# The third block of the first feed-forward by seven block products, and the state-space tables in the fourth block

## The chip, the cores and the metric

One core of a Trainium2 chip runs one launch of the kernel. The metric is device microseconds of that launch; the median of three runs of the kernel before is 1286.58 us (1286.36 to 1287.77). All data are float32; a product of float32 accuracy is made of three passes over rounded halves (`fp32r`): high by high, high by low, low by high.

The engines that matter here: TensorE (PE) multiplies, with operands in the on-chip memory SBUF and sums in PSUM; VectorE (DVE) and ScalarE (ACT) work element by element; GpSimd (POOL) does so too; SyncE (SP) only issues transfers (DMA). They run side by side, each through its own list of instructions, and wait for each other by semaphores.

## The reference, cut to what matters

A trunk of two layers for 576 tokens, a prompt of 512 and 64 sample tokens, with 1024 features. Layer 0 mixes with an mLSTM, layer 1 with a grouped complex state-space layer (S5); after each comes a feed-forward with 4096 hidden features.

```python
def sq_relu_mlp(x, w_up, w_down):
    h = jnp.square(jax.nn.relu(jnp.einsum('bld,df->blf', x, w_up)))
    return jnp.einsum('blf,fd->bld', h, w_down)

def s5_mixer(x, lam_re, lam_im, log_dt, b_re, b_im, c_re, c_im, d_skip, w_glu, h0_re, h0_im):
    ...
    a_re, a_im = mag * jnp.cos(li * dt), mag * jnp.sin(li * dt)
    ...
    bu_re = jnp.einsum('blgc,gpc->blgp', u, bb_re)
    ...   # h_t = a h_(t-1) + bu_t, complex, by an associative scan over time
    y = (jnp.einsum('gcp,blgp->blgc', c_re.astype(f32), h_re)
         - jnp.einsum('gcp,blgp->blgc', c_im.astype(f32), h_im) + ...)

for layer in range(2):
    x = x + mixer(rms_norm(x, norm_mix_g[layer]))
    x = x + sq_relu_mlp(rms_norm(x, norm_ffn_g[layer]), ffn_w_up[layer], ffn_w_down[layer])
```

The change touches the first feed-forward (layer 0) and, beside it, the tables that the state-space layer (layer 1) needs and that depend on weights alone.

## The kernel before, in words

Activations lie transposed: `x[:, k]` holds features 128k to 128k+127 on the partitions and the 576 tokens along them. A weight slab is 1024 by 128; its product (`product`, L444) is 8 k steps of 3 passes of two matmuls over 288 tokens. A slab comes by DMA to `raw`; ScalarE writes its rounded half `whi` (`split_hi`, L431), VectorE the rest `wlo` (`split_lo`, L438). Both have two buffers, so the slab after next is split as soon as a product is done, while TensorE makes the next one.

A feed-forward is cut into four blocks of 1024 hidden features: 8 up slabs, then a down product that adds the block's part to `x`. Blocks come in two kinds. In `block_pe`, `block_act`, `block_dve` (L2501, L1352, L2000) the down product is made of pairs of slabs; each pair is taken as a 2 by 2 matrix of blocks and made with seven block products instead of eight (`quad_product`, L2486): 84 matmuls a pair instead of 96, for sums of weight blocks (`sum_1` to `sum_4`) and of hidden blocks (`hidden_sums`) on VectorE. In `plain_pe`, `plain_act`, `plain_dve` (L2462, L1281, L1896) the down product is 8 plain slabs. Before the change blocks 0 and 1 of the first feed-forward and all four of the second are of the first kind, blocks 2 and 3 of the first of the second kind.

For an up slab in `plain_dve` VectorE does three things: `tbuf` (the rectified product times the row scale `R`), `wlo` of the slab after next, and `hid_lo` (what the rounded square `hid_hi` of ScalarE leaves over). For a down slab it adds the product to `x` (`add_down`, L1884), writes a scaled copy `unat` for the state-space layer (L1922), and splits `wlo`.

GpSimd makes the tables beside the plain blocks, in this order (L926 to L1008): `EC`, `ES`, cosines and sines for 64 time steps, by doubling, with six `cmul` of 1 to 32 steps; `PW`, the powers of the state's factor; `bb`, the input factors; `CA`, output factors times powers, in eight eighths of six instructions; `gains(0)`; the block form `bblk` of `bb`; `gains(1)`, `gains(2)`. `cmul` (L915) is six instructions: two products, a difference, two products, a sum, each step of which waits for the one before (`own.link`). TensorE transposes `gains` (`gains_turn`, L2450) and makes the taps of the state-space layer out of `bblk` and `CA` (`taps`, L2433) between the down slabs of block 3. GpSimd then sums the squares of `x` (`square_sums`, L512), and TensorE adds the last of them up (L2616) right after the last down slab; the state-space layer starts with that.

What stands in a row on each engine is written out by hand in the code; no scheduler reorders it. `UP`, `PLAIN` and `BEHIND` (L55 to L57) number the slabs, and the semaphore counts follow from them.

Of the kernel before, what the change touches and what calls it, by code (L numbers as in the profile page):

```python
# [56 lines left out]
BEHIND = (UP[1], PLAIN[0], UP[3], UP[4], UP[5])  # L57

# [51 lines left out]
def layer(b):  # L110
    return (0, b) if b < 2 else (1, b - 2)
# [15 lines left out]
def build(nc, x_prompt, x_sample, st_C, st_n, st_m, st_re, st_im, g_mix, g_ffn, g_fin, w_in, b_i, b_f,  # L127
# [16 lines left out]
    with ctx:  # L144
# [78 lines left out]
        with ExitStack() as s5_mem:  # L223
# [22 lines left out]
            with ExitStack() as s5_run:  # L246
# [6 lines left out]
                R2 = sb("R2", [P, COLS], stack=s5_run)  # L253
                taps0 = sb("taps0", [P, 16, P], stack=s5_run)
# [25 lines left out]
        gains_by = (cT[:].rearrange("p r (q j) c -> p r q (j c)", q=4), GS[:])  # L280
# [64 lines left out]
        def sems(names):  # L345
# [24 lines left out]
        (gate_pe, gate_act, am_ready, q4_clear_v_read, q4_ready, m_ready, dec_rhs, tk_pe, ex_ready) = sems(  # L370
            "gate_pe gate_act am_ready q4_clear_v_read q4_ready m_ready dec_rhs tk_pe ex_ready")
# [15 lines left out]
        (bb_done, pool_pre, taps_done, kt_act, taps_set, taps_out, h0_act) = sems(  # L387
            "bb_done pool_pre taps_done kt_act taps_set taps_out h0_act")
# [15 lines left out]
        q4_clear = v_read = q4_clear_v_read  # L404

# [80 lines left out]

        X_SLABS = {1: (I_OUT, 1), 2: (I_FFN[0] + 40, 1), 3: (I_GLU + 1, 2)}

        def wait_x(eng, stage, q, j=0):

            if stage == 4:
                eng.wait_ge(x_added, PRODUCTS * (20 + q // 2) + 6 + q % 2)
# [46 lines left out]

        OFF = [0, 512, 1024, 896]  # L540
# [3 lines left out]
        def _(sp):  # L544
# [131 lines left out]
            def plain_loads():  # L676
                for e in range(8):
                    load_up(PLAIN[0] + e, slab_up[0][:, :, 2 * D + e * P:2 * D + (e + 1) * P])
                sp.wait_ge(w_ready, split_no(PLAIN[0] + 1))
                sp.wait_ge(hid_ready, HID0[0] + 24)  # L680
                s5_loads()
                for f in (2, 3):
                    up, down = PLAIN[f - 2], PLAIN[f - 2] + 8
                    if f == 3:
                        with sp.Fori(0, 4) as j:
                            for q in range(2):
                                load_slab(sp, up + q, j, slab_up[0][:, :, bass.ds((f * D + q * P) + j * (2 * P), P)])
                        for q in range(2):
                            load_slab(sp, down + q, 0, slab_down[0][:, f, :, q * P:(q + 1) * P])
                        continue  # L690
                    with sp.Fori(0, 4) as j:
                        for q in range(2):
                            load_slab(sp, down + q, j, slab_down[0][:, f, :, bass.ds(q * P + j * (2 * P), P)])
# [15 lines left out]
            for b in range(2):  # L709
                block_loads(b)  # L710
# [17 lines left out]
            for k in range(KT):  # L728
                if k < 6:
                    load_slab(sp, I_FFN[0] + 42 + k, 0, slab_down[0][:, FF - 1, :, (k + 2) * P:(k + 3) * P])  # L730
# [65 lines left out]
            for b in range(2, 6):  # L796
                block_loads(b)
# [11 lines left out]
        def _(pool):  # L809
# [116 lines left out]
            pool.wait_ge(slab_done, pair_product(7, 7))  # L926
            pool.wait_ge(w_ready, split_no(PLAIN[0] + 1))
            one = lambda n, w: s5s[:, n, :].unsqueeze(2).to_broadcast([P, GP, w])

            nc.gpsimd.tensor_copy(EC[:, :, 0], s5s[:, COS8, :])  # L930
            own.link(nc.gpsimd.tensor_copy(ES[:, :, 0], s5s[:, SIN8, :]))
            n = 1
            while n < SP:
                step = [t[:, :, n - 1:n].to_broadcast([P, GP, n]) for t in (EC, ES)]
                tmp = [CT[:, i * GP * 32:i * GP * 32 + GP * n].rearrange("p (g c) -> p g c", c=n) for i in range(2)]
                cmul(EC[:, :, n:2 * n], ES[:, :, n:2 * n], (EC[:, :, 0:n], ES[:, :, 0:n]), step, tmp)
                n *= 2
# [10 lines left out]
            own.link(nc.gpsimd.tensor_scalar(PW[:, 2], PW[:, 1], -1.0, None, ALU.mult))  # L948
# [11 lines left out]
            for k in range(KT):  # L960
# [30 lines left out]

            gains(0, braw_row.rearrange("p (q c) -> p q c", q=4))
            pool.wait_ge(slab_done, product_no(PLAIN[1] + 7))
# [5 lines left out]
            last.then_inc(bb_done, 1)  # L999
            pool.wait_ge(bb_done, 1)  # L1000

            pool.wait_ge(hid_ready, HID0[1] - KT)
# [38 lines left out]
        def _(act):  # L1041
# [239 lines left out]
            def plain_act():  # L1281
                for f in (2, 3):
                    up, down = PLAIN[f - 2], PLAIN[f - 2] + 8
                    with act.Fori(0, 4) as j:
                        for q in range(2):
                            up_act(up + q, j, 8 * f + q + 2 * j)
                            nc.scalar.activation(tile(hid_hi, q + 2 * j), qbuf[:], ACT.Copy).then_inc(hhi_done, 1)
# [1416 lines left out]
```

## Time and profile before

| | |
|---|---|
| median of three runs | 1286.58 us |
| the profiled execution | 1288.25 us, span 1286.5 us |
| TensorE busy | 1257.9 us (98%) |
| VectorE busy | 892.3 us (69%) |
| ScalarE busy | 537.5 us (42%) |
| GpSimd busy | 345.5 us (27%) |
| TensorE in the chain that ended last | 86% |
| mean granted clock of TensorE | 0.998 |

The span is the profiled stretch of one execution; the rest of its time lies around it. The chain is followed back from the last instruction, at each step to what released it. Instructions are named by output and inputs. A duration can contain a wait, so a long one is not always work.

### The profile page before, as it was taken

Reading aid. Unit: us, or ns where it says so; the run is one execution under the profiler, and the core shown is the slowest. Engines: PE = TensorE matmul, PEld = TensorE weight load, DVE = VectorE, ACT = ScalarE, POOL = GpSimd, SP = SyncE. Lnnn points to the kernel's source line nnn. Section 1 sums busy time; section 2 is a strip of 40 time slices with the busy share of each in tenths; the row PEclk is TensorE's granted clock in tenths of the full one; section 3 lists DMA queues with packets and bytes.
Section 4 is the critical chain, followed back from the end, with each engine's and each line's share of the span. In section 5 each row is a group of like instructions: output and inputs, shape, how many; then the busy total and the mean of one; then the engine's idle time right before and its main releaser. Section 6 shows DMA issues by size and latency. Waiting matters only on the chain.

```text
span 1286.5 us, 24611 instructions
## 1 busy us (share of the span) xinstructions
PE 1257.9 (98%) x10060; PEld 1223.2 (95%) x10060; DVE 892.3 (69%) x1320; ACT 537.5 (42%) x834; POOL 345.5 (27%) x353
## 2 busy tenths in 40 slices
PE   8999999999999999999999999999999999999997
PEld 7999997799999999999999888999999999999997
DVE  4778857867786686754775696334885785785785
ACT  6434465432552552431442244223643543543553
POOL 1000036525000001999998661121000000000011
PEclk9999999999999999999999999999999999999999
DMA  7233224223223222332225995223223223223212
GB/s 190 67 99 98 67 77 104 76 66 115 66 96 101 65 98 67 81 107 82 82 76 132 185 158 149 83 83 112 82 70 111 82 70 111 82 71 111 82 66 74
DMA packets 208737, 122.07 MB, mean 95 GB/s; under 512 B 34704, under 2 KB 204360, under 8 KB 208656
## 3 DMA queue, kind: packets, MB, share of 16 engines
q1 hardware_dynamic: 205680, 119.70, 34.4%
q10 hardware_dynamic: 2976, 1.25, 0.7%
q8 instruction: 55, 0.90, 0.3%
q14 instruction: 26, 0.21, 0.1%
HBM read 110.18 MB, written 10.75 MB: 94 GB/s over the span
## 4 chain that ended last, share of the span: by engine, by line
PE 86%; DVE 6%; ACT 3%; issue 2%; DMA 1%; POOL 1%; SPq 0%; ACTq 0%; DVEq 0%; POOLq 0%
PE ps L457 54%; PE ps L2489 20%; PE ps L2256 5%; DVE wlo L441 1%; PE ps L2603 1%; DVE x L1974 1%; DMA U<-d_y 1%; PE ps L2372 1%; PE ps L2574 1%; PE ps L2459 1%; DVE Htok L1858 1%; PE ps L2591 1%; DMA xtok<-in_x_sample 0%; PE ps L2580 0%; ACT qkvo L1215 0%
## 5 line engine op out<-in xcount | busy, mean ns | idle before, releaser
L457 PE MATMUL ps<-xg_hi,whi 128*128 128x288 f32 x1232 | 264.1, 295 | 2.4 <-DVE wlo L441 1.9
L457 PE MATMUL ps<-xg_hi,wlo 128*128 128x288 f32 x1232 | 263.3, 295 | 0.0
L457 PE MATMUL ps<-xg_lo,whi 128*128 128x288 f32 x1232 | 261.4, 293 | 0.0
L457 PEld LDWEIGHTS ps<-xg_hi,whi 128*128 128x128 f32 x1232 | 196.8, 188 | 4.4 <-issue 2.0
L457 PEld LDWEIGHTS ps<-xg_lo,whi 128*128 128x128 f32 x1232 | 196.7, 187 | 0.0
L457 PEld LDWEIGHTS ps<-xg_hi,wlo 128*128 128x128 f32 x1232 | 196.2, 187 | 0.0
L441 DVE TENSOR_TENSOR wlo<-raw,whi 128x1024 fp32r<-128x1024 f32 x71 | 115.1, 1623 | 55.2 <-ACT whi L436 54.9
L436 ACT ACTIVATE whi<-raw 128x1024 fp32r<-128x1024 f32 x71 | 74.9, 1057 | 177.3 <-PE ps L457 170.7
L457 PE MATMUL ps<-hid_hi,whi 128*128 128x288 f32 x640 | 137.4, 296 | 2.7 <-DVE hid_lo L2118 2.0
L457 PE MATMUL ps<-hid_hi,wlo 128*128 128x288 f32 x640 | 136.8, 294 | 0.0
L457 PE MATMUL ps<-hid_lo,whi 128*128 128x288 f32 x640 | 136.1, 294 | 0.0
L2489 PE MATMUL ps<-hB_hi,whi 128*128 128x288 f32 x384 | 114.1, 297 | 0.9 <-DVE x L1974 0.9
L2489 PE MATMUL ps<-hB_hi,wlo 128*128 128x288 f32 x384 | 113.2, 295 | 0.0
L2489 PE MATMUL ps<-hB_lo,whi 128*128 128x288 f32 x384 | 113.1, 295 | 0.0
L1974 DVE TENSOR_TENSOR x<-x,ps 128x288 f32<-128x288 f32 x168 | 75.6, 452 | 49.6 <-PE ps L2489 49.5
L457 PEld LDWEIGHTS ps<-hid_hi,whi 128*128 128x128 f32 x640 | 102.0, 188 | 5.1 <-DVE hid_lo L2118 2.8
L457 PEld LDWEIGHTS ps<-hid_hi,wlo 128*128 128x128 f32 x640 | 102.1, 188 | 0.0
L457 PEld LDWEIGHTS ps<-hid_lo,whi 128*128 128x128 f32 x640 | 102.1, 187 | 0.0
L1034 POOL TENSOR_TENSOR acc<-hB 128x576 f32<-128x576 f32 x1 | 1.8, 1767 | 350.9 <-ACT hB L1349 350.9
L2489 PE MATMUL ps<-hB_hi,wx_hi 128*128 128x288 f32 x288 | 86.3, 300 | 2.2 <-DVE x L1974 2.2
L2489 PE MATMUL ps<-hB_lo,wx_hi 128*128 128x288 f32 x288 | 85.0, 295 | 0.0
L2489 PE MATMUL ps<-hB_hi,wx_lo 128*128 128x288 f32 x288 | 84.8, 295 | 0.0
(493 smaller groups left out, 2554.2 us busy)
## 6 DMA issues: line engine op xcount, KB each, us to landing
raw<-in_ffn_w_up SPq DMA_DIRECT2D x64, 512.0 KB, 4.0
raw<-in_ffn_w_down SPq DMA_DIRECT2D x24, 1024.0 KB, 5.0
raw<-in_ffn_w_down SPq DMA_DIRECT2D x16, 512.0 KB, 3.7
raw<-in_s_w_glu SPq DMA_DIRECT2D x16, 512.0 KB, 3.9
raw<-in_mlstm_w_in SPq DMA_DIRECT2D x13, 512.0 KB, 3.8
raw<-in_mlstm_w_out SPq DMA_DIRECT2D x8, 512.0 KB, 4.1
qraw<-in_mlstm_w_in SPq DMA_DIRECT2D x3, 1024.0 KB, 5.4
raw<-in_mlstm_w_in SPq DMA_DIRECT2D x3, 1024.0 KB, 5.3
```

The lines of the kernel that those rows point to most:

```text
L436: nc.scalar.activation(whi[:, s], raw[:, s], ACT.Copy).then_inc(whi_done, 1)
L441: nc.vector.tensor_tensor(wlo[:, s], raw[:, s], whi[:, s].bitcast(F32), ALU.subtract).then_inc(w_ready, 1)
L457: last = nc.tensor.matmul(ps[:, 2 * s + c, 0:HN], w[:, s, k, :], a[:, k, c * HN:(c + 1) * HN], start=(k == 0 and n == 0), stop=(k == KT - ...
L1858: V.tensor_tensor(Htok[:], OT[:, :, 0:DV], st5[:, 7, :].unsqueeze(2).to_broadcast([P, 5, DV]), ALU.mult).then_inc(htok_ready, 1)
L1974: V.tensor_tensor(xh, xh, ps[:, bank, 0:HN], op).then_inc(x_added, 1)
L2256: last = nc.tensor.matmul(out, w[wi][:, k, :], a, start=(first and k == 0 and n == 0), stop=(k == 3 and n == 2), skip_group_check=add)
L2372: last = nc.tensor.matmul(ps[0:TS, 5, 2 * E1:3 * E1], Qblk[:, b4 * TS:(b4 + 1) * TS], Cst[:, h % 2, b4, :], start=(b4 == 0), stop=(b4 == 3))
L2459: last = nc.tensor.transpose(ps[:, GB[k] + ri, q * P:(q + 1) * P], gains_by[k % 2][:, ri, q, :], ident[:])
L2489: last = nc.tensor.matmul(out, w[wi][:, k, :], hi[:, k, t, :], start=(first and k == 0 and n == 0), stop=(k == 3 and n == 2), skip_group_c ...
L2574: last = nc.tensor.matmul(ps[hf, 4 + ri, q * COLS:(q + 1) * COLS], GT[s][:, 4 * ri + q, hf], U2[:, 8 * k + 2 * q + g2, :], start=True, sto ...
L2591: nc.tensor.matmul(ps[hf, 6 + g2, q * COLS:(q + 1) * COLS], taps_of[k][:, 2 * q + g2, hf], U2[:, 8 * k + 2 * q + g2, :], start=(q == 0), s ...
L2603: last = nc.tensor.matmul(ps[:, 6 + g2, q * COLS:(q + 1) * COLS], CA[st, ri, 4 * k + q, 1:T + 1, :].rearrange("p j c -> p (j c)"), Hst[st, ...
```

## The change

The third block's down product is made by seven block products as well, so three blocks of the first feed-forward run through `block_*`, and the plain part holds the fourth block alone (`BLOCKS0 = 3`). GpSimd begins the tables after the third block instead of after the second. `EC` and `ES` move to VectorE, into the fourth block's down slabs (`first_turns`, `turns`), and so do six of the eight eighths of `CA` (`ca_half`, two halves for each eighth), mostly into its up slabs. `gains(0)` is written to `GS` instead of over `cT`, waits for the block's last `hid_lo`, and is transposed one down slab later.

```diff
-UP = (I_FFN[0], I_FFN[0] + 8, I_FFN[1], I_FFN[1] + 8, I_FFN[1] + 16, I_FFN[1] + 24)
-PLAIN = (I_FFN[0] + 16, I_FFN[0] + 32)
+UP = (I_FFN[0], I_FFN[0] + 8, I_FFN[0] + 16, I_FFN[1], I_FFN[1] + 8, I_FFN[1] + 16, I_FFN[1] + 24)
+BLOCKS0 = 3
+PLAIN = I_FFN[0] + 24
...
-        gains_by = (cT[:].rearrange("p r (q j) c -> p r q (j c)", q=4), GS[:])
+        gains_by = (GS[:], cT[:].rearrange("p r (q j) c -> p r q (j c)", q=4))
...
+        DVE_CA = 6
...
                 for e in range(8):
...
+                    load_up(PLAIN + e, slab_up[0][:, :, BLOCKS0 * D + e * P:BLOCKS0 * D + (e + 1) * P])
+                    if e == 3:
+                        sp.wait_ge(w_ready, split_no(PLAIN + 1))
+                        sp.wait_ge(hid_ready, HID0[0] + 12 * BLOCKS0)
+                        s5_loads()
...
-            pool.wait_ge(slab_done, pair_product(7, 7))
-            pool.wait_ge(w_ready, split_no(PLAIN[0] + 1))
+            pool.wait_ge(slab_done, pair_product(4 * BLOCKS0 - 1, 7))
+            pool.wait_ge(w_ready, split_no(PLAIN + 1))
...
-            nc.gpsimd.tensor_copy(EC[:, :, 0], s5s[:, COS8, :])
-            own.link(nc.gpsimd.tensor_copy(ES[:, :, 0], s5s[:, SIN8, :]))
-            n = 1
-            while n < SP:
...
-                cmul(EC[:, :, n:2 * n], ES[:, :, n:2 * n], (EC[:, :, 0:n], ES[:, :, 0:n]), step, tmp)
-                n *= 2
...
-            for k in range(KT):
+            for k in range(DVE_CA, KT):
...
+            pool.wait_ge(hid_ready, HID0[1] - KT)
             gains(0, braw_row.rearrange("p (q c) -> p q c", q=4))
...
+            pool.wait_ge(ca_ready, 1 + DVE_CA)
             gains(1)
...
+            spare = taps0[:].rearrange("p g m -> p (g m)")
+
+            def ca_half(part):
+
+                k, ri = divmod(part, 2)
...
+                tmp = [spare[:, i * N:(i + 1) * N].rearrange("p (g j c) -> p g j c", g=4, c=GC) for i in range(2)]
+                V.tensor_tensor(tmp[0], c[0], a[2 * ri], ALU.mult)
+                own.link(V.tensor_tensor(tmp[1], c[1], a[1 - ri], ALU.mult))
+                last = V.tensor_tensor(CA[:, ri, g], tmp[0], tmp[1], ALU.subtract)
...
+            def turns(n, ri):
+                step = [t[:, :, n - 1:n].to_broadcast([P, GP, n]) for t in (EC, ES)]
+                tmp = [spare[:, i * GP * 32:i * GP * 32 + GP * n].rearrange("p (g c) -> p g c", c=n) for i in range(2)]
+                V.tensor_tensor(tmp[0], EC[:, :, 0:n], step[ri], ALU.mult)
+                own.link(V.tensor_tensor(tmp[1], ES[:, :, 0:n], step[1 - ri], ALU.mult))
+                return V.tensor_tensor((EC, ES)[ri][:, :, n:2 * n], tmp[0], tmp[1], (ALU.subtract, ALU.add)[ri])
+
+            def first_turns():
+                V.tensor_copy(EC[:, :, 0], s5s[:, COS8, :])
+                own.link(V.tensor_copy(ES[:, :, 0], s5s[:, SIN8, :]))
+                for n in (1, 2, 4):
+                    for ri in range(2):
+                        own.link(turns(n, ri))
...
+                up, down = PLAIN, PLAIN + 8
+                for i in range(KT):
+                    slab = up + i
+                    dve.wait_ge(ps_free[slab % 2], slab // 2 + 1)
+                    V.tensor_tensor(tbuf[:], rbuf[:], R[:], ALU.mult).then_inc(scaled, 1)
+                    split_lo(dve, slab + 2, 0)
+                    dve.wait_ge(hhi_done, HID0[0] + 12 * BLOCKS0 + 1 + i)
+                    V.tensor_tensor(hid_lo[:, i], qbuf[:], hid_hi[:, i].bitcast(F32), ALU.subtract).then_inc(hid_ready, 1)
+                    if i == 1:
+                        dve.wait_ge(pw_bb_done, 1)
+                    if i:
+                        ca_half(3 * (i - 1) // 2 if i % 2 else 3 * i // 2 - 2)
+                        if i % 2 == 0:
+                            ca_half(3 * i // 2 - 1)
...
                     if k < 6:
                         split_lo(dve, down + 2 + k, 0)
+                    if k == 0:
+                        ca_half(10)
+                        ca_half(11)
+                    elif k == 1:
+                        first_turns()
+                    elif k == 2:
+                        own.link(turns(8, 0))
+                        own.link(turns(8, 1))
...
+                    elif k == 5:
+                        turns(32, 1).then_inc(ca_ready, 1)
+                        dve.wait_ge(ca_ready, 2 + DVE_CA)
...
                 act.wait_ge(taps_out, 16)
+                act.wait_ge(ca_ready, 2 + DVE_CA)
...
+                pe.wait_ge(pw_bb_done, 2)
+                pe.wait_ge(ca_ready, 1 + DVE_CA)
                 pe.wait_ge(gt_ready, 1)
...
                 for i in range(1, KT):
-                    if i == 1:
-                        pe.wait_ge(x_added, PRODUCTS * 8)
+                    if i == 2:
+                        pe.wait_ge(x_added, PRODUCTS * 4 * BLOCKS0)
                         gains_turn(0)
                     if i == 3:
                         taps()
```

The same in the order of the instructions, at three places. First VectorE in the fourth block's up half, before the change: one slab of the loop (`tbuf`, `wlo`, `hid_lo` as above; rows of registers and loop control stand between).

```order
L1903 TENSOR_TENSOR tbuf<-rbuf,R 128x576 [waits ps_free1]
L440 ISA
L441 TENSOR_TENSOR wlo<-raw,whi 128x1024 [waits whi_done]
L1905 REGISTER_ALU
L1906 ISA [waits hhi_done]
L1906 TENSOR_TENSOR hid_lo<-qbuf,hid_hi 128x576
```

And after it, the third slab and the start of the fourth (`taps` is the storage lent to the products of `ca_half`):

```order
L1917 TENSOR_TENSOR tbuf<-rbuf,R 128x576 [waits ps_free1,dve_step]
L444 TENSOR_TENSOR wlo<-raw,whi 128x1024 [waits whi_done]
L1920 TENSOR_TENSOR hid_lo<-qbuf,hid_hi 128x576 [waits hhi_done]
L1889 TENSOR_TENSOR taps<-cT,PW 128x576
L1890 TENSOR_TENSOR taps<-cT,PW 128x576
L1891 TENSOR_TENSOR CA<-taps 128x576 [waits dve_step]
L1889 TENSOR_TENSOR taps<-cT,PW 128x576 [waits q4_ca_ready]
L1890 TENSOR_TENSOR taps<-cT,PW 128x576
L1891 TENSOR_TENSOR CA<-taps 128x576 [waits dve_step]
L1917 TENSOR_TENSOR tbuf<-rbuf,R 128x576 [waits ps_free0,dve_step]
L444 TENSOR_TENSOR wlo<-raw,whi 128x1024 [waits whi_done]
L1920 TENSOR_TENSOR hid_lo<-qbuf,hid_hi 128x576 [waits hhi_done]
```

Two halves of `CA`, six instructions, now stand between the third slab's `hid_lo` and the fourth slab's `tbuf`; behind odd slabs it is one half.

Second VectorE in the fourth block's down half, before: the second and third slab.

```order
L1888 TENSOR_TENSOR x<-x,ps 128x576 [waits slab_done]
L1922 TENSOR_SCALAR unat<-x,vec 128x72x8 [waits ps_free0]
L441 TENSOR_TENSOR wlo<-raw,whi 128x1024 [waits whi_done]
L1888 TENSOR_TENSOR x<-x,ps 128x576 [waits slab_done]
L1922 TENSOR_SCALAR unat<-x,vec 128x72x8 [waits ps_free1]
L441 TENSOR_TENSOR wlo<-raw,whi 128x1024 [waits whi_done]
```

And after: the second slab, and the first 9 of the 20 instructions that follow it.

```order
L1872 TENSOR_TENSOR x<-x,ps 128x576 [waits slab_done,q4_ca_ready]
L1936 TENSOR_SCALAR unat<-x,vec 128x72x8 [waits ps_free0]
L444 TENSOR_TENSOR wlo<-raw,whi 128x1024 [waits whi_done]
L1906 COPY EC<-s5s 128x32
L1907 COPY ES<-s5s 128x32
L1901 TENSOR_TENSOR taps<-EC 128x32 [waits dve_step]
L1902 TENSOR_TENSOR taps<-ES 128x32
L1903 TENSOR_TENSOR EC<-taps 128x32 [waits dve_step]
L1901 TENSOR_TENSOR taps<-EC,ES 128x32 [waits dve_step]
L1902 TENSOR_TENSOR taps<-ES,EC 128x32
L1903 TENSOR_TENSOR ES<-taps 128x32 [waits dve_step]
L1901 TENSOR_TENSOR taps<-EC 128x64 [waits dve_step]
```

The copies and eighteen small products and sums stand before the third slab's add and before the `wlo` that the fifth slab needs.

Third GpSimd, before: the end of the last eighth of `CA`, `gains(0)`, and the clearing of `bblk` (`GS`, `cT` and `braw` are the storage that `gains` writes or borrows).

```order
L970 TENSOR_TENSOR ptmp<-cT,PW 128x576
L971 TENSOR_TENSOR CA<-ptmp 128x576 [waits pool_step]
L985 TENSOR_TENSOR cT<-bb,PW 128x512 [waits pool_step]
L986 TENSOR_TENSOR braw<-bb,PW 128x512
L987 TENSOR_TENSOR cT<-cT,braw 128x512 [waits pool_step]
L988 TENSOR_TENSOR cT<-bb,PW 128x512 [waits pool_step]
L989 TENSOR_TENSOR braw<-bb,PW 128x512
L990 TENSOR_TENSOR cT<-cT,braw 128x512 [waits pool_step]
L994 MEMSET bblk 128x2048 [waits slab_done]
```

And after:

```order
L957 TENSOR_TENSOR ptmp<-cT,PW 128x576
L958 TENSOR_TENSOR CA<-ptmp 128x576 [waits pool_step]
L972 TENSOR_TENSOR GS<-bb,PW 128x512 [waits hid_ready,pool_step]
L973 TENSOR_TENSOR braw<-bb,PW 128x512
L974 TENSOR_TENSOR GS<-GS,braw 128x512 [waits pool_step]
L975 TENSOR_TENSOR GS<-bb,PW 128x512 [waits pool_step]
L976 TENSOR_TENSOR braw<-bb,PW 128x512
L977 TENSOR_TENSOR GS<-GS,braw 128x512 [waits pool_step]
L982 MEMSET bblk 128x2048 [waits slab_done]
```

`gains(0)` now follows two eighths of `CA` instead of eight, and begins when VectorE has written the fourth block's last `hid_lo`.

## Rows read from the trace of the kernel before

**Rows 1.** Chain of waits, 411 to 722 us: start us, us, what
```profile
411.21 50.77 PE ps L457 x384
...
507.63 25.40 PE ps L457 x192
...
660.73 0.66 ACT rbuf L1264
...
667.41 0.87 PE ps L2459 x8
...
680.98 3.71 PE ps L2441 x128
...
698.84 19.04 PE ps L457 x144
```

**Rows 2.** VectorE's timeline, GpSimd idle or small: start us, us, engine, line, work
```profile
552.98 0.76 DVE L1906 TENSOR_TENSOR hid_lo<-qbuf,hid_hi 128x576 f32 x1 [0.55 <-ACT hid_hi L1287]
...
554.39 1.27 DVE L441 TENSOR_TENSOR wlo<-raw,whi 128x1024 fp32r<-128x1024 f32 x1
...
556.15 0.76 DVE L1906 TENSOR_TENSOR hid_lo<-qbuf,hid_hi 128x576 f32 x1 [0.50 <-ACT hid_hi L1287]
...
565.65 0.76 DVE L1888 TENSOR_TENSOR x<-x,ps 128x576 f32 x1 [2.28 <-PE ps L457]
```

**Rows 3.** VectorE's timeline, GpSimd at its tables
```profile
636.98 2.41 DVE L441 TENSOR_TENSOR wlo<-raw,whi 128x1024 fp32r<-128x1024 f32 x1
...
639.31 1.78 DVE L1906 TENSOR_TENSOR hid_lo<-qbuf,hid_hi 128x576 f32 x1
```

**Rows 4.** GpSimd's timeline, same stretch
```profile
636.48 1.83 POOL L968 TENSOR_TENSOR CA<-ptmp 128x576 f32<-128x576 f32 x1
638.38 2.10 POOL L969 TENSOR_TENSOR ptmp<-cT,PW 128x576 f32<-128x576 f32 x1
```

**Rows 5.** VectorE's and GpSimd's timelines, first mixer
```profile
203.59 1.02 DVE L1808 COPY nN<-Cst 128x4 f32<-128x4 f32 x1
...
203.54 1.04 POOL L872 TENSOR_TENSOR Kblk<-Kws,MB 64x512 f32<-64x512 f32 x1
...
211.89 0.17 DVE L1808 COPY nN<-Cst 128x4 f32<-128x4 f32 x1
```

**Rows 6.** GpSimd's timeline, the tables
```profile
510.12 0.24 POOL L930 COPY EC<-s5s 128x32 f32<-128x32 f32 x1 [191.77 <-DVE wlo L1929]
...
550.72 0.12 POOL L939 MEMSET PW<- 128x32 f32 x1
...
564.80 1.06 POOL L918 TENSOR_TENSOR ptmp<-s5s,braw 128x512 f32<-128x512 f32 x1
...
575.24 1.23 POOL L966 TENSOR_TENSOR ptmp<-cT,PW 128x576 f32<-128x576 f32 x1
...
584.22 1.23 POOL L966 TENSOR_TENSOR ptmp<-cT,PW 128x576 f32<-128x576 f32 x1
```

**Rows 7.** GpSimd's timeline, gains, taps, squares
```profile
655.34 1.51 POOL L985 TENSOR_TENSOR cT<-bb,PW 128x512 f32<-128x512 f32 x1
...
665.62 1.80 POOL L994 MEMSET bblk<- 128x2048 f32 x1
...
672.04 1.11 POOL L985 TENSOR_TENSOR GS<-bb,PW 128x512 f32<-128x512 f32 x1
...
688.80 0.46 POOL L1007 TENSOR_TENSOR ktap<-ktap,braw 128x128 f32<-128x128 f32 x1
```

**Rows 8.** Windows of TensorE: stretch, us, busy (x), granted clock, DMA share, GB/s
```profile
738.00:740.00 2.00, 0.99 (x21) 1.00 0.92 153
742.00:744.00 2.00, 2.00 (x27) 0.50 1.24 126
```

**Rows 9.** SyncE's queue, loads for the tables
```profile
538.29 3.32 SPq L702 DMA_DIRECT2D braw<-in_s_b_re  x2
...
547.09 0.43 SPq L706 DMA_DIRECT2D srow<-in_state_s_im  x1
```

More of the change, by code:

```diff
@@ L677, in plain_loads @@
                 for e in range(8):
[L678 to L693, printed above, removed]
+                    load_up(PLAIN + e, slab_up[0][:, :, BLOCKS0 * D + e * P:BLOCKS0 * D + (e + 1) * P])
[3 more added lines that the diff above has]
+                        s5_loads()
+                for q in range(2):
+                    load_slab(sp, PLAIN + 8 + q, 0, slab_down[0][:, FF - 1, :, q * P:(q + 1) * P])
             sp.wait_ge(out_done, 16 * 11)
@@ L707, in s5_loads @@
                                      a[0].rearrange("b (a g) p -> (b a) (g p)", g=2)[hf * P:(hf + 1) * P]).then_inc(st5_in, 16)
-            for b in range(2):
+            for b in range(BLOCKS0):
                 block_loads(b)
@@ L795, in _ @@
                     load_slab(sp, I_GLU + 4 + i, j, slab_glu[:, :, bass.ds(2 * P + D * (1 - i) + j * P, P)])
-            for b in range(2, 6):
+            for b in range(BLOCKS0, 7):
                 block_loads(b)
@@ L1281, in plain_act @@
             def plain_act():
[L1282 to L1287, printed above, removed]
-                    if f == 2:
-                        with act.Fori(0, 4) as j:
-                            for q in range(2):
-                                split_hi(act, down + 2 + q, j)
+                up, down = PLAIN, PLAIN + 8
+                with act.Fori(0, 4) as j:
+                    for q in range(2):
+                        up_act(up + q, j, 8 * BLOCKS0 + q + 2 * j)
+                        nc.scalar.activation(tile(hid_hi, q + 2 * j), qbuf[:], ACT.Copy).then_inc(hhi_done, 1)
                 for q in range(3):
@@ L1400, in _ @@
                 act.wait_ge(c_out[s], 16 * 3 * 4)
-            for b in range(2):
+            for b in range(BLOCKS0):
                 block_act(b)
@@ L1476, in _ @@
                     prep_hi(act, q, j, 3, 2, V_FFN1)
-            for b in range(2, 6):
+            for b in range(BLOCKS0, 7):
                 block_act(b)
@@ L2071, in block_dve @@
                 add_product(4 * b + 3, 7)
-                if b < 5:
+                if b < 6:
                     up_lo(UP[b] + 9)
-            for b in range(2):
+            for b in range(BLOCKS0):
                 block_dve(b)
@@ L2143, in _ @@
                     prep_lo(dve, k, 2, V_FFN1)
-            for b in range(2, 6):
+            for b in range(BLOCKS0, 7):
                 block_dve(b)
@@ L2557, in block_pe @@
                     quad_product(X, a22, T4, False, range(4), True).then_inc(slab_done, 1)
-            for b in range(2):
+            for b in range(BLOCKS0):
                 block_pe(b)
@@ L2652, in _ @@
             pe.wait_ge(ssend_rows, 1)
-            for b in range(2, 6):
+            for b in range(BLOCKS0, 7):
                 block_pe(b)
```

97 lines of the change are left out of this document (43 added, 54 removed).

## The prediction

> **What bounds the kernel now.** I read the page first: TensorE is busy almost the whole span and most of the chain is matmuls, so an edit counts only where it shortens TensorE's list or makes TensorE wait. Next the chain of waits through the first feed-forward [rows 1]: eight slab products take 50.77 us, 6.35 each. The second block (up and seven-product down) runs from 411.21 to 507.63, 96.42 us. The fourth block's up half ends at 660.73, so it began eight slabs earlier, at 609.96; the third block, with plain products, therefore took 102.33 us. The fourth block's down half ends 107.9 us after its up half began, and in the last three slabs (19.04 us) TensorE waits for nothing.
>
> Then I laid the timelines of VectorE and GpSimd over that stretch, since the change moves work from one to the other. Alone, a VectorE instruction on 128x576 with both inputs in SBUF takes 0.76 us and one on 128x1024 1.27; the three of an up slab, back to back with ScalarE's answers, take 3.17 (552.98 to 556.15) [rows 2]. While GpSimd works on its tables the same instructions take 1.78 and 2.41 [rows 3]. The starts and ends tell why: `wlo` is issued at 636.98, inside a GpSimd instruction that ends at 638.31, and ends 1.08 after that; GpSimd's next one is issued at 638.38 and ends 1.09 after `wlo` did [rows 3, 4]. One waits for the other's end: they alternate. The add of a product, with one input in PSUM, keeps 0.76 [rows 2]. Size does not help: a copy of four elements per partition took 1.02 us, not 0.17, since a GpSimd instruction ran from 203.54 [rows 5]. So I count: while both engines have work, each VectorE instruction that reads SBUF twice (and each copy or scaled copy) costs the rest of a GpSimd instruction besides its own time.
>
> **The third block.** 96.42 in place of 102.33: 5.9 us gained. Its TensorE code, its loads and its VectorE work are those of the second block, so I look for no new wait in it. GpSimd's tables, which began 2.5 us after the third block's start [rows 1, 6], now begin 2.5 us after the fourth's. Call T the start of the fourth block's up half.
>
> **The fourth block, up half.** VectorE gets table work here: the six eighths come as twelve halves of three 128x576 instructions, 2.3 us a half by the 0.76 of [rows 2]; nine stand before the last `hid_lo`. Alone this just fits: the second slab's `hid_lo` ends at T+12.7+3.7, then come six slabs at 3.17 and nine halves at 2.3, together 39.7, so T+56.1; TensorE needs that tile at T+50.8+5.6=T+56.3 (seven of the eight k steps of the first down slab). But GpSimd is at work. It needs 14 us for the powers (550.72 to 564.80), so until T+16.5, and then has 6 instructions of `bb`, 4 small ones and 12 of its two eighths (9.0 us an eighth) [rows 6]; VectorE has 45 instructions in that time, so nearly all of GpSimd's are waited for once. Their lengths from T+18 on: 15.6 for the twelve, about 4.5 for the rest of `bb`, 1.2 for the small ones, 21.3 together; less 0.1 of each that overlaps and the 0.5 us gaps in which VectorE waits for ScalarE anyway, six times, 16. TensorE feels it first at the sixth slab, whose `wlo` stands behind two halves, and in full at the last `hid_lo`. Term: +16; bounds 0 (they share without cost) and +21.
>
> **`gains(0)`.** It used the storage of `cT`, which VectorE now still reads, so it goes to `GS` and waits for the last `hid_lo`. Before, it ran from 655.34 to 665.62, 10.3 us beside VectorE [rows 7], and was over at the end of the up half. TensorE's transposes of it now come one slab later: 0.8 (last k step) and 6.35 after that `hid_lo`, but the table needs 10.3. Term: +3; bounds 0 and +4 (six instructions alone would fit). The clearing and filling of `bblk`, 6.4 us (665.62 to 672.04), follows and ends just before `taps` asks for it.
>
> **The first turns.** After the second down slab VectorE issues two copies and eighteen tiny instructions (32 to 128 elements), before the `wlo` that the fifth slab needs. From the last `hid_lo` on, VectorE's own time up to that `wlo` is about 19 us (three halves 6.9, three rounds of add, scaled copy and `wlo` 2.8 each, twenty small ones about 0.2 each). GpSimd has in that time `gains(0)`, the copies of `bblk`, `gains(1)` and `gains(2)` (16.8 us from 672.04 to 688.80 [rows 7]) and the first squares: some 20 instructions of 1.1 to 1.4, each waited for: 22 us more, 41 together. TensorE gets there after 0.8 + 6.35 + 3 + 0.9 (transposes) + 6.35 + 3.7 (`taps`) + 6.35 = 27.5 us [rows 1]. Term: +13; bounds 0 and +16.
>
> **The later turns.** A round of 2.8 us plus 2.5 (256 elements), 4.2 (512) and twice 3.8 (1024, three at 1.27) plus two waits for squares (instructions of the size of 1.23 in [rows 6]) makes 7.9, 9.6 and 9.2 twice, against 6.35 per slab. Some 3 us of slack stand before `wlo` is missed: about 4 us of waiting. The seventh tile's add comes late too, so its square and with it the row sums that open the state-space layer start about 2 us after the last product, where now they follow at once. Term: +6; bounds 0 and +9.
>
> In the Trainium skill, "SBUF — State Buffer", section "Who interferes with whom", says that a VectorE instruction with two SBUF inputs and a GpSimd instruction that reads SBUF exclude each other for the whole instruction, whichever comes second waiting it out; it is against this change, as it makes twenty tiny instructions as dear as twenty long ones. The trace agrees by the four-element copy (1.02 against 0.17). If the two shared bandwidth instead, a small instruction would double to 0.4, and with 14 us less on VectorE's way the first turns would cost nothing: +19 in all.
>
> The rest I cost at nothing, with its cover. SyncE now issues the loads of `braw` and `srow` from T+2.5 on, ahead of the fifth up slab's weights; the eight issues held its queue for 9.2 us (538.29 to 547.52 [rows 9]), so those weights are asked for by T+12 and ScalarE wants them at T+20. `taps_set`, for which SyncE holds back the last down slab's load, comes while tile 3 is still to be stored, since the tiles are late as well. ScalarE's new wait before it fetches the first taps is over one slab before their use. If a cover went, each would cost a few us more, on the slower side. None of the terms can be below nothing: each only adds instructions or waits.
>
> **Sum.** -5.9 + 16 + 3 + 13 + 6 = +32. The profiled execution took 1288.25 us, 1.67 above the median of the runs, 1286.58; I take the difference to the median: 1318.6, say 1318. Where TensorE stands still, its clock may fall too: at 742 to 744, a little after a stretch in which TensorE was busy 0.99 of 2 us, the granted clock was 0.50, the lower of its two levels, 1.2 instead of 2.4 GHz [rows 8], which costs 1 us or a little more where TensorE is the bound. Four long waits make that 0 to 7 on top; since VectorE is late then, I count none in the sum and take 7 into the range.
>
> **Rivals.**
> 1. The two engines hardly hinder each other. Then VectorE's list fits (T+56.1 against T+56.3), `gains(0)`, six instructions of 1.1 to 1.3 as at 672.04 [rows 7], is ready as TensorE comes, and only the 5.9 stays: 1280.7. For it: the add from PSUM is never slowed; against it: [rows 3, 4]. It decides from the point where table instructions keep 0.76 us beside GpSimd's 1.23.
> 2. The up half suffers, but the tiny instructions slip between GpSimd's: of the 22 us of waits in the first turns the twelve or so before tiny ones go, TensorE's 13 vanish, and of the later turns some 4 stay: -5.9 + 16 + 3 + 4 = +17, 1303.7. For it: many of GpSimd's instructions wait 0.1 us for their predecessor, a gap that a tiny one could use; against it: the four-element copy.
> 3. Both engines' waits are about half of what I count, GpSimd being done sooner because VectorE lets it pass while it waits for ScalarE: -5.9 + 19 = +13, or less, down to 0: 1287 to 1300.
>
> **How the numbers follow.** My forecast, 1306 to 1330, 0.60; rival 2, 1299 to 1306, 0.16; rival 3, 0.11, of which 0.03 lies within 0.2% of the time before (2.6 us, about what a measurement of this kernel tells from no change); rival 1, 0.13, faster. From 1292 to 1330 leaves out rival 1, part of rival 3 and 0.04 above. Faster 0.13, same 0.03, slower 0.84.
>
> **What would show it.** In the profile after: the third block 96.4 us long; in the fourth block's up half VectorE instructions of 1.6 to 2.4 us and TensorE waiting for `wlo` at the sixth slab, some 8 us; the first down slab ending near T+73 instead of T+57.5; tiny instructions of the first turns at about 1 us each; a wait of TensorE for `wlo` before the fifth down slab of over 10 us; the row sums at T+146 instead of T+107.9. Table instructions of 0.7 to 0.8 us while GpSimd is busy, or a fourth block without waits, would make it wrong.

## The result, and the profile after

The changed kernel took 1316.38 us (median of 4 runs, 1315.98 to 1317.06) against 1286.7 for the kernel before (4 runs): 1.023 times as long, 95% interval 1.0212 to 1.0247. The forecast was 1318, range 1292 to 1330. The profiled execution took 1315.98 us with a span of 1314.3, which is 27.8 more than the span before. The profile before is of an execution 1.6 above its median, so the medians, 29.7 apart, are the fairer measure.

| | before | after |
|---|---|---|
| TensorE busy | 1257.9 us, 98% of the span | 1258.8 us, 96% |
| VectorE busy | 892.3 us, 69% | 967.1 us, 74% |
| GpSimd busy | 345.5 us, 27% | 248.2 us, 19% |
| third block | 102.33 us | 96.43 us |
| row sums after the start T of the fourth block | 107.9 us | 144.1 us |
| from the row sums to the end | 568.6 us | 566.4 us |

Pieces of the chain of waits after (start, us, what), which answer to [rows 1]:

```profile
507.37 50.77 PE ps L460 x384
...
568.48 35.33 PE ps L2512 x264
...
603.80 12.71 PE ps L460 x96
...
712.67 1.99 DVE wlo L444
...
737.07 2.00 DVE wlo L444
...
747.90 2.91 PE ps L2639 x32
```

The third block runs from 507.37 to 603.80 with no wait of TensorE over 0.2 us. In the fourth only two slabs (`x96`) pass before the chain leaves TensorE: from 616.5 to 744.6 it holds not one matmul, but VectorE's instructions, with a few of ScalarE's between them in the up half. The chain before had TensorE for nearly all of that block. TensorE's waits in that stretch (engine and line, releaser: us in total, times, longest):

```profile
PE ps L460 <- DVE wlo L444: 22.3, 5, 9.8
PE ps L2490 <- POOL GS L977: 2.9, 1, 2.9
PE ps L460 <- DVE hid_lo L1920: 1.7, 1, 1.7
PE ps L2639 <- POOL acc L525: 0.6, 1, 0.6
```

VectorE's timeline in the up half, first beside GpSimd, then alone (start, us, engine, line, operation, tiles); it answers to [rows 2, 3]:

```profile
631.55 1.78 DVE L1890 TENSOR_TENSOR taps<-cT,PW 128x576 f32<-128x576 f32 x1
633.37 1.87 DVE L1891 TENSOR_TENSOR CA<-taps 128x576 f32<-128x576 f32 x1
...
642.09 2.23 DVE L444 TENSOR_TENSOR wlo<-raw,whi 128x1024 fp32r<-128x1024 f32 x1
...
655.23 0.75 DVE L1890 TENSOR_TENSOR taps<-cT,PW 128x576 f32<-128x576 f32 x1
```

GpSimd's timeline in the same stretch:

```profile
629.39 1.62 POOL L953 TENSOR_TENSOR ptmp<-cT,PW 128x576 f32<-128x576 f32 x1
630.98 1.75 POOL L954 TENSOR_TENSOR ptmp<-cT,PW 128x576 f32<-128x576 f32 x1
632.80 1.82 POOL L955 TENSOR_TENSOR CA<-ptmp 128x576 f32<-128x576 f32 x1
```

Read the two together: VectorE's 631.55 ends at 633.33, GpSimd's 630.98 at 632.73, VectorE's 633.37 at 635.24, GpSimd's 632.80 at 634.62. Put in order, each end of VectorE's comes 0.6 us after one of GpSimd's, and GpSimd's next end 1.3 us after that: they take turns. Once GpSimd has nothing to do (after 650.9) the same lines take 0.75.

The first turns on VectorE:

```profile
692.99 1.11 DVE L1906 COPY EC<-s5s 128x32 f32<-128x32 f32 x1
694.00 0.19 DVE L1907 COPY ES<-s5s 128x32 f32<-128x32 f32 x1
694.22 1.27 DVE L1901 TENSOR_TENSOR taps<-EC 128x32 f32<-128x32 f32 x1
695.41 0.22 DVE L1902 TENSOR_TENSOR taps<-ES 128x32 f32<-128x32 f32 x1
...
699.15 1.16 DVE L1901 TENSOR_TENSOR taps<-EC 128x64 f32<-128x64 f32 x1
700.23 1.14 DVE L1902 TENSOR_TENSOR taps<-ES 128x64 f32<-128x64 f32 x1
...
712.50 2.16 DVE L444 TENSOR_TENSOR wlo<-raw,whi 128x1024 fp32r<-128x1024 f32 x1
```

The last row is the `wlo` of the fifth down slab; TensorE had ended the fourth at 704.92 and stood still for 9.8 us. GpSimd at the same time:

```profile
694.12 1.29 POOL L974 TENSOR_TENSOR cT<-cT,gtmp 128x512 f32<-128x512 f32 x1
695.49 1.12 POOL L975 TENSOR_TENSOR cT<-bb,PW 128x512 f32<-128x512 f32 x1
...
699.12 1.11 POOL L972 TENSOR_TENSOR GS<-bb,PW 128x512 f32<-128x512 f32 x1
700.18 1.11 POOL L973 TENSOR_TENSOR gtmp<-bb,PW 128x512 f32<-128x512 f32 x1
```

What follows a long wait is seen in windows of TensorE (stretch, us, busy (matmuls), granted clock, DMA share, GB/s):

```profile
632.00:636.00 4.00, 3.54 (x27) 1.00 0.00 1
636.00:640.00 4.00, 0.00 (x0) 0.73 0.00 0
640.00:644.00 4.00, 0.00 (x0) 0.50 0.00 0
644.00:648.00 4.00, 3.54 (x15) 0.50 0.46 131
648.00:652.00 4.00, 4.00 (x32) 0.99 0.00 0
...
684.00:688.00 4.00, 2.72 (x14) 0.70 0.41 103
...
716.00:720.00 4.00, 4.00 (x20) 0.53 0.33 81
...
740.00:744.00 4.00, 4.00 (x21) 0.57 0.42 90
```

### The profile page after: what moved, and what is told of

Read it like the earlier page. It is cut to its first block, busy times and chain, and to the rows that moved or that the text cites. A ratio compares the mean times of both kernels' runs of the same rounds, so it can differ in the third digit from the quotient of the medians.

```text
span 1314.3 us, 24382 instructions
## 1 busy us (share of the span) xinstructions
PE 1258.8 (96%) x10012; PEld 1223.1 (93%) x10012; DVE 967.1 (74%) x1458; ACT 546.5 (42%) x850; POOL 248.2 (19%) x279
## 4 chain that ended last, share of the span: by engine, by line
PE 76%; DVE 18%; ACT 3%; issue 2%; POOL 1%; ACTq 0%; DVEq 0%; POOLq 0%
PE ps L460 44%; PE ps L2512 23%; PE ps L2286 5%; DVE wlo L444 2%; DVE taps L1901 1%; DVE CA L1891 1%; DVE taps L1890 1%; DVE taps L1889 1%; DVE x L2004 1%; PE ps L2402 1%; DVE hid_lo L1920 1%; DVE Htok L1842 1%; DVE taps L1902 1%; DVE tbuf L1917 0%; DVE ES L1903 0%
## 5 line engine op out<-in xcount | busy, mean ns | idle before, releaser
L2512 PE MATMUL ps<-hB_hi,whi 128*128 128x288 f32 x448 | 133.1, 297 | 1.1 <-DVE x L2004 1.1
L2512 PE MATMUL ps<-hB_hi,wlo 128*128 128x288 f32 x448 | 132.0, 295 | 0.0
L2512 PE MATMUL ps<-hB_lo,whi 128*128 128x288 f32 x448 | 131.9, 294 | 0.0
L460 PE MATMUL ps<-hid_hi,whi 128*128 128x288 f32 x512 | 112.7, 302 | 14.7 <-DVE wlo L444 11.9
L444 DVE TENSOR_TENSOR wlo<-raw,whi 128x1024 fp32r<-128x1024 f32 x55 | 81.1, 1476 | 52.3 <-ACT whi L439 52.2
L460 PE MATMUL ps<-hid_lo,whi 128*128 128x288 f32 x512 | 111.3, 299 | 0.0
L460 PE MATMUL ps<-hid_hi,wlo 128*128 128x288 f32 x512 | 110.7, 297 | 0.0
L2039 DVE TENSOR_TENSOR tbuf<-rbuf,R 128x576 f32<-128x576 f32 x56 | 42.4, 758 | 72.5 <-ACT rbuf L1341 72.4
L2512 PEld LDWEIGHTS ps<-hB_hi,whi 128*128 128x128 f32 x448 | 84.1, 188 | 2.8 <-DVE x L2004 2.7
L2512 PEld LDWEIGHTS ps<-hB_hi,wlo 128*128 128x128 f32 x448 | 84.2, 188 | 0.0
```

The source lines that it names most:

```text
L444: nc.vector.tensor_tensor(wlo[:, s], raw[:, s], whi[:, s].bitcast(F32), ALU.subtract).then_inc(w_ready, 1)
L460: last = nc.tensor.matmul(ps[:, 2 * s + c, 0:HN], w[:, s, k, :], a[:, k, c * HN:(c + 1) * HN], start=(k == 0 and n == 0), stop=(k == KT - ...
L2039: V.tensor_tensor(tbuf[:], rbuf[:], R[:], ALU.mult).then_inc(scaled, 1)
L2512: last = nc.tensor.matmul(out, w[wi][:, k, :], hi[:, k, t, :], start=(first and k == 0 and n == 0), stop=(k == 3 and n == 2), skip_group_c ...
```

## The experiments

The kernel before ran beside each group, at 1286.69 to 1287.19 us. Two theories stood against each other. The first: VectorE and GpSimd share a way into SBUF that one holds for a whole instruction, so table work moved from one to the other is paid for by whoever waits. The second: VectorE simply got too much work for the slab's 6.35 us.

**`no_tables`: what the third block is worth.**

```diff
-                    if i:
-                        ca_half(...)
...
                     if k == 0:
+                        V.memset(CA[:, :, 0:24], 0.5).then_inc(ca_ready, DVE_CA)
```

> The changed kernel with all of VectorE's table work left out (memsets put constants in place of six eighths of CA and of the turn tables). What stays is the third block by seven products, GpSimd's own tables and gains(0) behind the last hid_lo. Theory: the third block's 5.9 us are a real gain and the rest is the table work: 1286.6 - 5.9 + up to 3 for gains(0) = 1281 to 1284. Rival (the third block or the later GpSimd work costs by itself): above 1287.

1280.50 us, ratio 0.9951 (0.9934 to 0.9968), 0.5 below what was expected. The chain of waits:

```profile
604.04 63.46 PE ps L460 x480
...
711.69 3.52 PE ps L2623 x32
```

Ten slabs without a wait, row sums at T+107.7. So the 5.9 us are there, and GpSimd's own work in its later place costs nothing by itself, `gains(0)` neither: alone it is ready as TensorE comes. Everything lost comes with VectorE's table work, by itself or beside GpSimd's.

**`ca_psum`: the same work, one operand elsewhere.**

```diff
+                if part in (0, 8):
+                    own.link(V.tensor_copy(powers, PW[:, :, :, 2 * part:2 * part + 16]))
-                a = [PW[:, v, :, g]...
-                tmp = [spare[:, i * N:(i + 1) * N]... for i in range(2)]
+                a = [powers[:, v, :, h]...                       # powers in PSUM
+                tmp = [... for t in (spare[:, 0:N], flat[:, 432:432 + N])]   # flat in PSUM
```

> The changed kernel, with one operand of each instruction of VectorE's halves in PSUM (half of the powers copied there by VectorE, two copies in all, and the second product); the same arithmetic, no fewer instructions. Theory (VectorE and GpSimd wait for each other only where VectorE's instruction has both inputs in SBUF): the halves' instructions keep about 0.76 us beside GpSimd's, not 1.8; only the three instructions of a slab are still waited for, some 12 at 0.6; the first down slab ends near T+63 (T+72.2 now), the wait at the sixth slab is under 3 us, the first turns still cost their 10 us: 1306 us (1302 to 1310). Rival (both engines are slowed whenever both work, wherever the operands lie): halves' instructions stay at 1.5 to 1.9, 1314 to 1318. Second rival (ScalarE or the loads set the up half): instructions shorter, time unchanged.

1305.43 us, 11 less. The first down slab ended at T+63.6, in the changed kernel at T+72.2. VectorE's timeline:

```profile
636.68 1.98 DVE L1925 TENSOR_TENSOR hid_lo<-qbuf,hid_hi 128x576 fp32r<-128x576 f32 x1
638.59 0.74 DVE L1894 TENSOR_TENSOR taps<-cT,ps 128x576 f32<-128x576 f32 x1
639.25 0.75 DVE L1895 TENSOR_TENSOR ps<-cT,ps 128x576 f32<-128x576 f32 x1
640.04 0.75 DVE L1896 TENSOR_TENSOR CA<-taps,ps 128x576 f32<-128x576 f32 x1
640.83 0.76 DVE L1922 TENSOR_TENSOR tbuf<-rbuf,R 128x576 f32<-128x576 f32 x1
641.50 2.45 DVE L444 TENSOR_TENSOR wlo<-raw,whi 128x1024 fp32r<-128x1024 f32 x1
```

GpSimd's at that time:

```profile
638.13 1.63 POOL L953 TENSOR_TENSOR ptmp<-cT,PW 128x576 f32<-128x576 f32 x1
639.71 1.23 POOL L954 TENSOR_TENSOR ptmp<-cT,PW 128x576 f32<-128x576 f32 x1
641.02 1.85 POOL L955 TENSOR_TENSOR CA<-ptmp 128x576 f32<-128x576 f32 x1
```

The three table instructions run at 0.75 right through GpSimd's, and the one of GpSimd's that lies almost wholly beside them (639.71) keeps 1.23; `hid_lo` and `wlo`, with both inputs in SBUF, still wait, and so do GpSimd's beside instructions of that kind (1.63 and 1.85). No instruction was taken away (two copies were added), so VectorE's amount of work was not the cause in the up half; where the operands lay was. The Trainium skill, "SBUF — State Buffer", section "Who interferes with whom", says that a VectorE instruction with at most one SBUF input, outside its 2-port modes, does not contend with GpSimd; the trace agrees by 0.75 against 1.78.

**`quiet`: the other side.**

```diff
-            cmul(bb[:, 0], bb[:, 1], ...)
+            own.link(nc.gpsimd.memset(bb[:], 0.5))
-            for k in range(DVE_CA, KT):
-                ...
+            own.link(nc.gpsimd.memset(CA[:, :, 4 * DVE_CA:], 0.5))
```

> The changed kernel with VectorE's work and its operands untouched, but GpSimd nearly silent in the up half: its six instructions of bb and its two eighths of CA are left out (two memsets put constants in their place). Theory (a VectorE instruction with two SBUF inputs waits only while GpSimd has one of its own): the halves' instructions take 0.76 us in SBUF, the first down slab ends near T+60, some 12 to 13 us are gained, as much or a little more than by PSUM operands; the first turns still wait for gains(1), gains(2): 1303 us (1300 to 1306). Rival (VectorE's 45 instructions are too many for the up half by themselves): above 1310.

1301.65 us, 14.7 less. VectorE's timeline, early in the up half and where `gains(0)` begins:

```profile
627.19 0.75 DVE L1878 TENSOR_TENSOR taps<-cT,PW 128x576 f32<-128x576 f32 x1
...
660.21 0.75 DVE L1878 TENSOR_TENSOR taps<-cT,PW 128x576 f32<-128x576 f32 x1
660.88 1.67 DVE L1879 TENSOR_TENSOR taps<-cT,PW 128x576 f32<-128x576 f32 x1
```

With eighteen GpSimd instructions gone the up half's whole loss goes (the last `hid_lo` ends at T+56, the first down slab at T+57.1). The second theory falls by this run alone: VectorE's 45 instructions are all still there.

**`dve_8`: all eight eighths on VectorE, in SBUF.**

```diff
-        DVE_CA = 6
+        DVE_CA = 8
...
+                        for part in range(12, 16):
+                            ca_half(part)
```

> The changed kernel with all eight eighths by VectorE, operands in SBUF as before, so GpSimd has none (the last four halves stand behind the second down slab, the first turns one slab later). Theory (what counts is the sum of both engines' work that shares the port): an eighth costs VectorE 4.6 us and GpSimd 9, so 18 us of GpSimd's go and 9 come; up half some 10 us better (first down slab near T+62), down half 9 or so worse: 1313 us (1307 to 1320). Rival (VectorE's own list is the limit, GpSimd only adds a little): 9 us more work on VectorE, 1323 or above. Rival (only GpSimd's eighths hurt): 1306 or below.

1313.30 us, as the sum of both engines' work had it (1313). The up half gained (last `hid_lo` at T+59), and then TensorE waited 7.2 us for the table before `taps` and 9.3 us for a `wlo`.

**`no_first` and `psum_nofirst`: the price of the tiny instructions.**

```diff
-                V.tensor_copy(EC[:, :, 0], s5s[:, COS8, :])
-                ...
+                V.memset(EC[:, :, 0:8], 0.5)
+                own.link(V.memset(ES[:, :, 0:8], 0.5))
```

> The changed kernel with the twenty tiny instructions of the first turns left out (two memsets put constants in their place, so the first eight columns of the two turn tables are not computed). Theory (each tiny instruction waits out one of GpSimd's): VectorE is some 17 us earlier at the fifth down slab's wlo, the 9.8 us wait of TensorE there goes, with the lower clock behind it 1 to 2 more: 1305 us (1302 to 1308). Rival 2 of the prediction (tiny instructions slip between, and the wait comes from halves, squares and rounds that are late anyway): no more than 3 us, 1313 or above.

> Halves with an operand in PSUM, and the twenty tiny instructions of the first turns left out as well (two memsets in their place): the first turns' price where the up half is not late. Leaving them out gained 7.0 us in the changed kernel. Theory (each waits out a GpSimd instruction, 19 us in all, of which TensorE feels what its slack does not cover): the wait of 10.9 us before the fifth down slab goes, 8 to 11 us gained against 1305.4: 1296 us (1294 to 1298). Rival (half of the wait comes from the rounds around them): 4 us or less, 1301 or above.

1309.39 and 1298.59 us: 7.0 less than the changed kernel, 6.8 less than `ca_psum`. Both fall between what the theory and the rival gave. TensorE's waits for `wlo` from 690 to 752, in the changed kernel:

```profile
PE ps L460 <- DVE wlo L444: 11.6, 2, 9.8
```

And in `no_first`, with VectorE's turn of 16 columns there:

```profile
PE ps L460 <- DVE wlo L444: 5.2, 2, 4.0
```

```profile
712.30 1.52 DVE L1903 TENSOR_TENSOR EC<-taps 128x512 f32<-128x512 f32 x1
713.85 1.80 DVE L1901 TENSOR_TENSOR taps<-EC,ES 128x512 f32<-128x512 f32 x1
```

The 9.8 us wait is gone, but another of 4.0 has come. The turn of 16 columns, whose round takes 8.8 us in the changed kernel, now meets GpSimd's squares and takes 12.9 (from the add at 706.19 to that at 719.08). GpSimd's list must be waited out by whichever of VectorE's instructions run beside it; what the tiny ones no longer wait for, the next ones do here.

**A version to beat both.** `psum_7` puts seven eighths through PSUM and gives the small turns to GpSimd, which stood idle from 650.9 to 675.0.

```diff
+            for n in (1, 2, 4, 8, 16):          # on GpSimd, ahead of its eighth
+                ...
+                cmul(EC[:, :, n:2 * n], ES[:, :, n:2 * n], ...)
```

> A version to beat both: seven eighths by VectorE with an operand in PSUM, one by GpSimd; the two copies and the turns of 1 to 16 columns go back to GpSimd, into the stretch in which it waits for the last hid_lo (24 us idle now); the turn of 32 columns stays on VectorE, in the fourth and fifth rounds of the down half. Theory: VectorE's list fits its slabs (25.4 + 14 halves of 2.3, of which nine before the last hid_lo) but for some waits of the slab's three instructions for GpSimd's; up term 0 to 5, first turns 0, gains(0) 3, later 0 to 3: 1286.6 - 5.9 + 3 to 11 = 1284 to 1292. Rival (waits wherever the operands lie): 1300 or above.

1299.16 us: missed by 7, and just short of the rival's 1300. The last `hid_lo` came at T+63 (the instructions of a slab still wait), the table before `taps` 3.2 us late, and the turn of 32 columns met GpSimd's last table work and the squares (1.5 to 2.5 us an instruction, where alone it is 1.2). `relief` takes more off the shared way:

```diff
-                nc.scalar.activation(qbuf[:], tbuf[:], ACT.Square)...
+                nc.scalar.activation(qps, tbuf[:], ACT.Square)...          # qps in PSUM
-                    V.tensor_scalar(steps(unat[:, k % 6]), blocks(x[:, k]), gain(V_MIX1, k), ...)
+                    nc.scalar.activation(steps(unat[:, k % 6]), blocks(x[:, k]), ACT.Identity, scale=...)
-            gains(2)                            # to behind the squares
```

> The version with seven eighths by VectorE through PSUM and the turns up to 16 columns on GpSimd, with less left on the shared port and later due times: qbuf of the fourth block lies in PSUM too, so hid_lo is no longer waited for; the scaled copies that feed the state-space layer go from VectorE to ScalarE; the halves stand 1, 1, 2, 1, 2, 1, 2 behind the up slabs and 2, 2 behind the first down slabs; gains(0), the taps and gains(1) are asked for one slab later, and gains(2) is made behind the squares. Theory: up half without waits over 1 us, taps near T+79, row sums near T+113, where T+114 is even with the kernel before: 1286 us (1282 to 1291). Rival (GpSimd's list, some 90 us, does not fit the block however VectorE is relieved, or the deferred gains(2) and taps hold up the state-space layer): 1292 to 1299.

> The same with the scaled copies left on VectorE: eight more instructions of 0.79 us that read SBUF and wait for GpSimd's. Theory: 3 to 6 us slower than with them on ScalarE. Rival (these copies stand where VectorE has slack): equal within 1 us.

1290.02 us, and 1292.34 with the scaled copies on VectorE, 2.3 apart where 3 to 6 were expected; the runs of the two overlap (1288.39 to 1293.52, 1290.79 to 1295.04), so what the copies cost stays unclear. Row sums came at T+112.2, as expected; then `gains(2)` and the later ones, some 7.2 us each, held up the state-space layer (574.2 us from the row sums to the end, 568.6 before). `relief_2` puts `gains(2)` back and lets ScalarE square the tiles.

> The relieved version once more: in the first one the row sums came at T+112.2, but gains(2), put behind the squares, made GpSimd's eight tables (7.2 us each) the bound of the state-space layer, some 7 us. Here gains(2) stands ahead of the squares again, and ScalarE squares the tiles, so GpSimd only adds them up. Theory: row sums near T+112 still, the rest 567 us as in the other kernels: 604 + 112 + 567 + 2 = 1285 us (1282 to 1288). Rival (GpSimd's adds and gains(2) do not fit behind the taps): row sums at T+116 or later, 1289 or above.

1290.66 us: its chain shows the rival in another form.

```profile
701.27 1.42 POOL ktap L1005
702.70 0.37 SPq L739
...
703.12 6.74 DMA raw<-in_ffn_w_down
...
709.93 1.06 ACT whi L439
```

The last tap came behind `gains(2)`, SyncE held back its store and, behind that, the last down slab's load; TensorE waited 4.5 us for that slab's `wlo`. It is the queue that the prediction cost at nothing because `taps_set` came early enough; here it did not. `relief_3` has the tap ahead of `gains(2)`:

> The second relieved version with GpSimd's order mended: there gains(2) stood ahead of the last tap, which ended 10 us late (701.27 + 1.42), so SyncE's store of the taps and behind it the load of the last down slab came late. Here the last tap comes first, then gains(2), then the adds; ScalarE squares into three buffers (one in the storage of U2). Theory: the taps are stored near 693, no wait of TensorE over 2 us, row sums near T+112, the rest 567: 604 + 112 + 567 + 2 = 1285 us (1282 to 1288), a tie or a hair ahead of the kernel before. Rival (GpSimd's gains(2) and six adds behind the taps take it past 717): 1288 to 1291.

1286.39 us against 1286.93, ratio 0.9992 (0.9983 to 1.0001): a tie. Row sums at 715.10, T+111.3. It wins back 30 us of the change, but no more than that: of the 6.2 us by which its fourth block starts earlier than before (T at 603.78, not 609.96), 3.4 go in the fourth block (T+111.3 against T+107.9) and 1.6 behind the row sums (570.2 us against 568.6).

## Why the prediction was right, step by step

The sum was +32. Its terms reach as far as the row sums, and these came 30.0 us later (747.90 against 717.88); the medians are 29.7 apart, the spans 27.8. The path and the places of the waits were right. That the sum came so close is partly luck: the first turns were counted 3.2 too dear, the later turns and TensorE's lower clock together 2.8 too cheap.

- The third block: -5.9 expected, 102.33 to 96.43 measured, and `no_tables` is 6.6 under the kernel before that ran beside it, by the medians 1280.50 and 1287.1. Right.
- The up half: +16 expected. The first down slab ended at T+72.2 where T+57.5 was before: +14.7. It was felt first at the sixth slab, where the `wlo` ended at 644.3 and TensorE had stood since about 635.5, 8.9 us in the waits where some 8 were expected. `ca_psum` and `quiet` show that the shared way is the cause. GpSimd's powers took 10.1 us there (606.28 to 616.4), not the 14 of [rows 6], so its list began a little earlier.
- `gains(0)`: a wait of 3 expected, 2.9 measured, because it takes 10.1 us beside VectorE (675.04 to 685.1); where VectorE had no table work it was not waited for. But as a term of its own it is doubtful: the chain runs through VectorE here, so without these 2.9 TensorE would have stood as much longer before the fifth slab. The same holds for every wait of TensorE from here on; together they are VectorE's list, and only their sum is a price.
- The first turns: +13 expected, 9.8 measured. The place and the wait were right; the step that failed in size is "each waited for". In the rows above, the second instruction of a pair that does not depend on the first took 0.19 to 0.22 in some pairs and 1.14 in another. Issue order tells them apart: at 695.41 VectorE's second came before GpSimd's next (695.49) and passed, at 700.23 it came after it (700.18) and waited. GpSimd's next comes 0.08 after the end of the one before where it has to wait for that one, and 0.05 ahead of it where it does not; the first is the gap that rival 2 named. Of the tiny second ones five passed and two waited, so twenty took 18.1 us (692.99 to 711.1) where 4 of their own and 22 of waiting, shared with the halves, had been counted. The four-element copy that the step was taken from was issued behind GpSimd's (203.59 and 203.54 in [rows 5]), so it could not show the other case. The whole kernel gains 7.0, not 9.8, when the twenty are left out, since the rounds behind them then do the waiting.
- The later turns: +6 expected. Without waits the fifth slab would start at T+81.6 (the row sums of before, 717.88, less four slabs of 6.35 and 0.9 for a transpose); it started at T+110.9, 29.3 late, and the row sums were 36.2 late: +6.9. The rounds took 7.2, 8.8, 8.4 and 8.4 us between the adds, where 7.9, 9.6, 9.2 and 9.2 were expected. TensorE's own waits there are only 2.4 us (1.8 for a `wlo`, 0.6 before the row sums, where 2 were expected); for the rest it ran at the lower clock (20 and 21 matmuls in 4 us in the windows), while VectorE's rounds set the pace.
- The clock: no term, 0 to 7 in the range. The clock was 0.50 after the first long wait, 0.70 after the second, 0.50 to 0.57 after the next ones: 15 matmuls in 3.54 us where 27 had run. Of the 29.3 us at the fifth slab 27.4 are the three terms above (14.7, 2.9 and 9.8); the 1.9 left are TensorE's slower running behind the second wait, where the clock was low. Since VectorE made the chain, a full clock there would only have lengthened the wait after it: counting none in the sum was right.
- From the row sums to the end the changed kernel was 2.2 us faster, for which the sum had no term. It is the profile before that is long there: in `no_tables`, `ca_psum`, `quiet`, `dve_8` and `no_first`, too, this stretch takes 566.4 to 567.0. TensorE has waits of 1.0 and 0.3 us in it before for nothing that the profile shows; as only one profile of that kernel is kept, the cause stays open.

Rival 1 (no hindrance, 1280.7) is the time that `no_tables` reaches without the tables, and fell by the rows at 1.78. Rival 2 (tiny ones slip between) holds for the second of a pair only, and only where GpSimd's next is issued later. Rival 3 would have had half the waits; 36.2 us of lateness at the row sums, counted from T, against 38 is not half.

## What to carry to other kernels

Moving element-wise work from GpSimd to VectorE frees little while both read SBUF: the two eighths that `dve_8` moved took 18 us of work off GpSimd by the expectation's count, and the kernel gained 3. Add up VectorE's instructions that read two SBUF tiles (its copies too, 1.11 us where one waited and 0.19 where one did not, and its scaled copies, up to 1.48 in `psum_7` in place of 0.79) and GpSimd's that read SBUF, and compare the sum with the stage, rather than each engine alone. GpSimd's clearing of `bblk` (685.08 to 686.88), which reads nothing, was not waited for: VectorE's instruction at 685.78 took 0.76. Where work must run beside GpSimd, put one operand of each VectorE instruction into PSUM; here that brought back 11 us, by the medians 1316.38 and 1305.43. Giving work to ScalarE instead was compared by itself only for the scaled copies, and the gain is not clear of the spread. And when such work is taken out at one place, look at which instruction next to it will wait instead.

## What was not expected of the hardware

- The prediction expected TensorE's clock to fall about a long wait; the rows show when. The fall came within the wait of 8.9 us (0.73 in 636 to 640, 0.50 in 640 to 644), TensorE ran at the lower of its two levels for some 4 us after it (644 to 648), and at full clock in the next 4.
- Which tiny VectorE instruction waits goes by the order of issue, not by size. In `dve_8` a second product of 128x32 waited (1.15), as GpSimd's next was issued 0.03 us ahead of it, while one of 128x128 there, issued 0.01 us ahead of GpSimd's, took 0.28. In all the traces kept here no second product that was issued ahead of GpSimd's next waited for it, from 128x32 to 128x1024. This is read from the starts in the profile; no run changed the order by itself to test it.
